# Stick-breaking attention with the queries on the partitions: sigmoids from the banks and a running product scanned backwards

### Which function is being tuned?

```python
for i in range(S // Q_BLOCK):                       # 4 blocks of 128 queries
    q0, q1 = i * Q_BLOCK, (i + 1) * Q_BLOCK
    z = jnp.einsum('bqhd,bkhd->bhqk', q[:, q0:q1], k[:, :q1]) * scale
    strict = tk[None, :] < tq[:, None]              # keys before the query
    log_fail = jnp.where(strict, jax.nn.log_sigmoid(-z), 0.0)
    between = lax.cumsum(log_fail, axis=-1, reverse=True) - log_fail
    a = jnp.where(strict, jnp.exp(jax.nn.log_sigmoid(z) + between), 0.0)
    outs.append(jnp.einsum('bhqk,bkhd->bqhd', a, v[:, :q1]))
```

### What was edited?

The keys go to the free dimension and the **queries** to the partitions. A step is now one block of 128 queries (`i`, 0 to 3) of a pair of heads (`c`, 0 to 7): 32 steps, `STICK_STEPS`, each with L = 128 (i + 1) keys for both heads, one head in either half of the 128 rows. A step goes through five pieces of work:

- PE: the scores of both heads, L columns each, in banks 0 and 1 or 2 and 3.
- ACT: two sigmoids over 2 L elements, straight from the banks: of -z into `FAIL` (three buffers in `XN`, with a column of zeros behind each), and of z into `CHANCE` (four buffers).
- DVE: for each head one `tensor_tensor_scan` in place over `FAIL`, from the last key to the first: the state is multiplied by the element, then the maximum is taken with a row of `LAST_DIAGONAL`, which is one at the query's own key and zero elsewhere. Then one product of `CHANCE` with the scan's result shifted by one key.
- PE: 2 (i + 1) transposes into banks 4 and 5; ACT: one copy of 2 L elements to `A_TURNED`; three rounds after the scores (`STICK_AHEAD`).
- PE: the values, 2 (i + 1) products of 128 columns, the two heads by turns in the two halves of bank 6 or 7, one round later; ACT: the bank's copy to `HT` after a pair's last step.

The clamp, Exp, Ln, maximum, sums over keys and GpSimd's selects are gone, and so are the constants `neg_ge` (its room of 128 columns stays, as `room`) and `neg_ones` (its 128 columns leave the table of constants). SP waits for 32 steps in place of 16 heads.

```diff
+        STICK_STEPS = SB_HEADS // 2 * T
+        STICK_AHEAD = 3
+        FAIL = [xn_flat[:, 2 * STICK_PAD * n:2 * STICK_PAD * (n + 1)].rearrange("p (m n) -> p m n", m=2) for n in range(3)]
+        CHANCE = [SCR[:, 1024 * n:1024 * (n + 1)].rearrange("p (m n) -> p m n", m=2) for n in range(4)]
+        A_TURNED = [SCR[:, 4096 + 1024 * n:4096 + 1024 * (n + 1)] for n in range(2)]
...
# SP
-                        sp.wait_ge(o_full, SB_HEADS)
+                        sp.wait_ge(o_full, STICK_STEPS)
...
# PE
+                    for r in range(STICK_STEPS + STICK_AHEAD + 1):
+                        if r < STICK_STEPS:
+                            c, i = divmod(r, T)
+                            if r >= 2:
+                                pe.wait_ge(chance_ready, r - 1)
+                            for m in range(2):
+                                rows = slice(HD * m, HD * (m + 1))
+                                last = pe.matmul(stick_scores(r)[:, m, :], QT[rows, c, i * P:(i + 1) * P], KT[rows, c, 0:P * (i + 1)], start=True, stop=True)
+                            last.then_inc(z_full, 1)
+                        s = r - STICK_AHEAD
+                        if 0 <= s < STICK_STEPS:
+                            pe.wait_ge(a_ready, s + 1)
+                            if s:
+                                pe.wait_ge(a_copied, s)
+                            for kt in range(s % T + 1):
+                                for m in range(2):
+                                    last = pe.transpose(STICK_TURNED[:, (2 * kt + m) * P:(2 * kt + m + 1) * P], CHANCE[s % 4][:, m, kt * P:(kt + 1) * P], ident)
+                            last.then_inc(a_turned, 1)
+                        s = r - STICK_AHEAD - 1
+                        if s >= 0:
+                            c, i = divmod(s, T)
+                            pe.wait_ge(a_copied, s + 1)
+                            if i == 0 and c >= 2:
+                                pe.wait_ge(o_drained, c - 1)
+                            for kt in range(i + 1):
+                                for m in range(2):
+                                    last = pe.matmul(PS[HD * m:HD * (m + 1), 6 + c % 2, i * P:(i + 1) * P], V[:, kt, (2 * c + m) * HD:(2 * c + m + 1) * HD],
+                                                     A_TURNED[s % 2][:, (2 * kt + m) * P:(2 * kt + m + 1) * P], start=kt == 0, stop=kt == i, skip_group_check=True)
+                            last.then_inc(o_full, 1)
...
# ACT
+                    for r in range(STICK_STEPS + STICK_AHEAD + 2):
+                        if r < STICK_STEPS:
+                            L = P * (r % T + 1)
+                            act.wait_ge(z_full, r + 1)
+                            if r >= 3:
+                                act.wait_ge(a_ready, r - 2)
+                            elif r == 0:
+                                act.wait_ge(fail_padded, 1)
+                            act.activation(FAIL[r % 3][:, :, S - L:S], stick_scores(r), ACT.Sigmoid, scale=-1.0).then_inc(fail_ready, 1)
+                            if r >= 4:
+                                act.wait_ge(a_turned, r - 3)
+                            act.activation(CHANCE[r % 4][:, :, 0:L], stick_scores(r), ACT.Sigmoid).then_inc(chance_ready, 1)
+                        s = r - STICK_AHEAD
+                        if 0 <= s < STICK_STEPS:
+                            L = 2 * P * (s % T + 1)
+                            act.wait_ge(a_turned, s + 1)
+                            if s >= 2:
+                                act.wait_ge(o_full, s - 1)
+                            act.copy(A_TURNED[s % 2][:, 0:L], STICK_TURNED[:, 0:L]).then_inc(a_copied, 1)
+                        s = r - STICK_AHEAD - 2
+                        if s >= 0 and s % T == T - 1:
+                            c = s // T
+                            act.wait_ge(o_full, s + 1)
+                            act.copy(HT[:, c, :], PS[:, 6 + c % 2, :]).then_inc(o_drained, 1)
...
# DVE
+                    for n in range(3):
+                        last = dve.memset(FAIL[n][:, :, S:S + 1], 0.0)
+                    last.then_inc(fail_padded, 1)
+                    settle(dve.memset(LAST_DIAGONAL[:, 0:S - P], 0.0))
+                    settle(dve.tensor_copy(LAST_DIAGONAL[:, S - P:S], ident))
+                    for s in range(STICK_STEPS):
+                        L = P * (s % T + 1)
+                        back = slice(S - 1, S - 1 - L if L < S else None, -1)
+                        fail, chance = FAIL[s % 3], CHANCE[s % 4][:, :, 0:L]
+                        dve.wait_ge(fail_ready, s + 1)
+                        for m in range(2):
+                            last = dve.tensor_tensor_scan(fail[:, m, back], fail[:, m, back], LAST_DIAGONAL[:, back], 0.0, ALU.mult, ALU.max)
+                        settle(last)
+                        dve.wait_ge(chance_ready, s + 1)
+                        dve.tensor_tensor(chance, chance, fail[:, :, S - L + 1:S + 1], ALU.mult).then_inc(a_ready, 1)
```

More of the change, by code:

```diff
@@ L103, in shape_constants @@
         "before": (p < c),
-        "neg_ge": -1.0 * (p >= c),
+        "room": np.zeros((P, P)),
         "ones": np.ones((P, P)),
-        "neg_ones": -np.ones((P, P)),
         "gla_cum": -1.0 / 16 * (same & (p <= c)),
@@ L679, in group_stored, with stick_scores @@
             eng.wait_ge(mod_stored[g % 2], 16 * (g // 2 + 1))
[L681 to L690, removed]
+        STICK_STEPS = SB_HEADS // 2 * T
+        STICK_AHEAD = 3
+        LAST_DIAGONAL = const("alibi")
+        STICK_PAD = S + 1
+        xn_flat = XN.rearrange("p t n -> p (t n)")
+        FAIL = [xn_flat[:, 2 * STICK_PAD * n:2 * STICK_PAD * (n + 1)].rearrange("p (m n) -> p m n", m=2) for n in range(3)]
+        CHANCE = [SCR[:, 1024 * n:1024 * (n + 1)].rearrange("p (m n) -> p m n", m=2) for n in range(4)]
+        A_TURNED = [SCR[:, 4096 + 1024 * n:4096 + 1024 * (n + 1)] for n in range(2)]
+        def stick_scores(s):
+            return PS[:, 2 * (s % 2):2 * (s % 2) + 2, 0:P * (s % T + 1)]
+        STICK_TURNED = PS[:, 4:6, :].rearrange("p b n -> p (b n)")
         def soft_plan(stage):
@@ L1808, in silu_piece @@
                     settle(pool.tensor_tensor(gate, gate, PR[:, t, C_CB + cols.start:C_CB + cols.stop], ALU.mult))
[L1810 to L1815, removed]
             def store_group(g):
@@ L1863, in _ @@
                     rstd(T * GH, GDV, 1e-6, group_rstd)
[L1864 to L1871, removed]
                 if stage.kind == "experts":
@@ L2076, in _ @@
                 if stage.kind == "stick":
[L2077 to L2086, removed]
-                        dve.tensor_tensor(E_BUF[g % 2], E_BUF[g % 2], stick_view(g)[:, 0:STICK_W], ALU.max).then_inc(sp_raw, 1)
-                        if g + 1 < SB_HEADS:
-                            clamp(g + 1)
-                        if g % 2 and g >= 3:
-                            c = g // 2 - 1
-                            dve.wait_ge(o_full, 2 * c + 2)
-                            dve.tensor_copy(HT[:, c, :], PS[:, 6 + c % 2, :]).then_inc(o_drained, 1)
-                    c = SB_HEADS // 2 - 1
-                    dve.wait_ge(o_full, SB_HEADS)
-                    dve.tensor_copy(HT[:, c, :], PS[:, 6 + c % 2, :]).then_inc(o_drained, 1)
+                    for n in range(3):
[13 more added lines that the diff above has]
+                        dve.tensor_tensor(chance, chance, fail[:, :, S - L + 1:S + 1], ALU.mult).then_inc(a_ready, 1)
                 if stage.kind == "otrans":
```

11 lines of the change are left out of this document (5 added, 6 removed).

### What did one profiled run look like?

The page is one execution under the profiler, slowest core; times in us unless marked ns, Lnnn a source line. Parts: engine busy times, 40 slices in busy tenths (PEclk is TensorE's granted clock), DMA queues, the critical chain, the costliest instruction groups (busy, mean ns, idle before and its releaser), DMA issues.

```text
span 2872.8 us, 34774 instructions
## 1 busy us (share of the span) xinstructions
PE 2412.6 (84%) x13016; PEld 1574.1 (55%) x13016; DVE 1069.6 (37%) x1818; ACT 683.6 (24%) x1263; POOL 333.1 (12%) x682
## 2 busy tenths in 40 slices
PE   4988687877778898999687878777997899998797
PEld 3864474443334686554443434435886665886664
DVE  3237633222222422322432222225337625237524
ACT  3124410000000313551000000004316304216312
POOL 0000102212111000210122112120003000003000
PEclk9999778999999999999799999999998699998699
DMA  5249556999998331004599999994230021220010
GB/s 224 88 176 370 218 205 277 420 420 419 421 420 368 148 118 61 0 7 198 229 420 420 420 420 419 419 404 166 88 108 1 1 103 39 88 92 16 1 74 37
DMA packets 132153, 612.22 MB, mean 213 GB/s; under 512 B 28132, under 2 KB 28166, under 8 KB 72282
## 3 DMA queue, kind: packets, MB, share of 16 engines
q1 hardware_dynamic: 114064, 579.27, 50.2%
q0 software_dynamic: 11456, 16.88, 1.6%
q10 hardware_dynamic: 6544, 14.85, 1.3%
HBM read 604.57 MB, written 26.26 MB: 220 GB/s over the span
## 4 chain that ended last, share of the span: by engine, by line
PE 51%; DMA 30%; DVE 10%; ACT 5%; issue 3%; ACTq 1%; SPq 1%; POOL 0%; POOLq 0%; DVEq 0%
DMA normed_by_feature<-in_expert_w_up 28%; PE banks L1000 8%; PE banks L1002 8%; PE banks L1001 8%; PE banks L1238 5%; PE banks L1173 4%; PE banks L1028 2%; PE banks L1256 2%; DVE normed_by_token L2410 1%; PE banks L957 1%; PE banks L1099 1%; PE banks L1303 1%; DVE weight_ring_rounded L1945 1%; PE banks L1342 1%; DMA normed_by_feature<-y_rows 1%
## 5 line engine op out<-in xcount | busy, mean ns | idle before, releaser
L1238 PE MATMUL banks<-weight_ring,scratch 128*64 128x256 f32 x3264 | 396.3, 388 | 120.8 <-DMA weight_ring<-in_expert_w_gate 78.4
L1238 PEld LDWEIGHTS banks<-weight_ring,scratch 128*64 128x64 f32 x3264 | 227.1, 138 | 316.4 <-DMA weight_ring<-in_expert_w_gate 115.5
L1000 PE MATMUL banks<-weight_ring_rounded,scratch_rounded 128*128 128x512 f32 x704 | 278.1, 395 | 12.9 <-issue 8.8
L1002 PE MATMUL banks<-weight_ring_rounded,scratch_rounded 128*128 128x512 f32 x704 | 276.2, 392 | 0.0
L1001 PE MATMUL banks<-weight_ring_rounded,ormed_by_feature_rounded 128*128 128x512 f32 x704 | 275.8, 392 | 0.0
L2268 DVE TENSOR_SCALAR scratch<-scratch 128x256 f32<-128x256 f32 x68 | 20.0, 294 | 573.6 <-ACT scratch L1645 573.6
L1945 DVE TENSOR_TENSOR weight_ring_rounded<-weight_ring,weight_ring_rounded 128x4096 fp32r<-128x4096 f32 x30 | 132.7, 4424 | 222.8 <-ACT weight_ring_rounded L1456 222.8
L1238 PE MATMUL banks<-normed_by_feature,scratch 128*64 128x256 f32 x1088 | 130.8, 384 | 38.0 <-DMA normed_by_feature<-in_expert_w_up 38.0
L1000 PEld LDWEIGHTS banks<-weight_ring_rounded,scratch_rounded 128*128 128x128 f32 x704 | 133.3, 189 | 45.8 <-issue 14.2
L1456 ACT CAST weight_ring_rounded<-weight_ring 128x4096 fp32r<-128x4096 f32 x30 | 108.3, 3618 | 186.5 <-DMA weight_ring<-in_diff_w_in 64.5
L1002 PEld LDWEIGHTS banks<-weight_ring_rounded,scratch_rounded 128*128 128x128 f32 x704 | 133.2, 189 | 28.2
(11 more groups left out here) (344 smaller groups left out, 3644.2 us busy)
## 6 DMA issues: line engine op xcount, KB each, us to landing
weight_ring<-in_expert_w_gate SPq DMA_DIRECT2D x136, 1024.0 KB, 27.2
weight_ring<-in_expert_w_up SPq DMA_DIRECT2D x68, 1024.0 KB
weight_ring<-in_expert_w_down SPq DMA_DIRECT2D x68, 1024.0 KB, 27.6
normed_by_feature<-in_expert_w_up SPq DMA_DIRECT2D x68, 1024.0 KB
normed_by_token<-in_expert_w_down SPq DMA_DIRECT2D x68, 1024.0 KB, 27.8
weight_ring<-in_ada_w SPq DMA_DIRECT2D x20, 2048.0 KB, 12.3
weight_ring<-in_w_in SPq DMA_DIRECT2D x12, 2048.0 KB, 8.2
weight_ring<-in_diff_w_in SPq DMA_DIRECT2D x6, 2048.0 KB, 8.6
```

Source lines behind the costliest of these rows:

```text
L1000: pe.matmul(out_ap, left_high, right_high, start=k == 0, stop=False)
L1002: last = pe.matmul(out_ap, left_high, right_low, start=False, stop=k == KD - 1)
L1238: last = pe.matmul(PS[ROWS * half:ROWS * (half + 1), 1 + n // 2, 0:HIDDEN // 2], XGT[:, j, h, :], w[:, j, HIDDEN // 2 * half:HIDDEN // 2 * ...
```

### How fast was the old version?

| what | before |
|---|---|
| runs, median (lowest to highest) | 2869.92 us (2869.02 to 2873.38) |
| profiled execution: time, span | 2874.8 us, 2872.8 us |
| TensorE busy, mean granted clock | 2412.6 us (84%), 0.938 |
| VectorE, ScalarE, GpSimd busy | 1069.6, 683.6, 333.1 us |
| transfers | 612.22 MB, mean 213 GB/s |

### What happened to the run time?

Faster: a run takes 3.3% less time than it did.

| what | before | after |
|---|---|---|
| runs, median (lowest to highest) | 2871.65 us (2869.02 to 2874.98), 4 runs | 2777.61 us (2773.17 to 2778.28), 4 runs |
| ratio after / before, 95% interval | | 0.9671 (0.9655 to 0.9686) |
| profiled execution: time, span | 2874.8, 2872.8 us | 2777.05, 2775.2 us |
| `stick`, first scores to first product of `attn_out` | 175.8 us | 79.1 us |
| TensorE's mean granted clock | 0.938 | 0.938 |

The change makes the kernel 94.0 us faster, where 2869.92 - 2779 = 91 was forecast (2869.92 was the median of three of the runs before). Of the 97.6 us between the two profiled spans, 175.8 - 79.1 = 96.7 lie in the one stage.

What follows compares the result with a forecast made beforehand. Bound: a ring through three engines, 10.44 us a head. New stage: DVE 80.1 + filling 1.0 + draining 3.8 = 84.9 us against 175.8, 90.9 less: median 2779 us. Own range 2766 to 2795; wider range 2763 to 2804.

Steps and rivals of the forecast that it cites:

- the ring: In old `stick`, scores, clamp, Exp, load, Ln, load, Exp wait on each other in turn: 10.44 us a head.
- DVE's sum: In new `stick`, DVE's scans and product: 9.67 us a pair, 77.3 for eight, 80.1 us after dividing by 0.965.
- The overlap of neighbouring instructions: On DVE in new `stick`, instructions that don't wait overlap by 0.05 us, once a step: 0.20 a pair.
- No row shows a scan: Claim that the profile prices no DVE scan; bounds 1.046 and 6.33 ns an element, 2.09 taken.
- rival 1: In `stick`, the scan goes at the product's 1.046 ns an element: stage 78.8 us, 68 with ACT's overlaps; chance 0.12.
- rivals 4 and 5: `stick`'s scan costs 3 to 6.3 ns an element, chance 0.06; or over 6.4, making the kernel slower, chance 0.03.
- The table load "at nothing": Load before `stick`'s first sigmoid, hidden by ACT's idle time: costs nothing, 1.3 us if done only behind the wait.
- The filling: Start of new `stick` until DVE runs: first scores 0.5, a sigmoid 0.37, waits 0.1, together 1.0 us.
- Draining: End of `stick` after DVE's last product: transposes 1.1, copy 1.02, values 1.6, waits 0.1, together 3.8 us.
- gaps on ACT that end with DVE: Sign in new `stick` that the forecast is right: ACT's idle gaps end when DVE finishes; no size given.
- rival 2: TensorE sits at its lower clock level in `stick`: stage 138 us, median 2832, or 110 and 2804; chance 0.07.
- rival 3: In `stick`, sigmoid and copy can't share a table, two loads a step: stage 164 us, median 2858; chance 0.03.

### Why was the prediction right?

**What bounded the kernel** was read rightly: a ring of ACT, DVE and TensorE's scores, not TensorE's share. The loads, taken out, give time; TensorE's sums, taken out, give none. What the prediction didn't say is how near TensorE's work stood behind the ring, 9.18 against 10.44 us a head. The change gains 96.7 us because it takes away that too: 8.53 us for two heads, as the run without the scan and with one sigmoid shows it.

**DVE's sum** was 9.67 us a pair and 80.1 us with the loss to waits; DVE ran from 1117.50 to 1191.53, 74.0 us, 6.1 less. The scan was right, 2.08 ns an element against 2.09. Two terms were mis-sized. The overlap of neighbouring instructions was counted once a step and at 0.05; two scans of 512 take 2.34 us together, where one takes 1.208, so 0.08, and each step has such places twice. And the loss was 1.5%, not the 3.5% taken from the second block's attention: DVE is busy 72.9 of those 74.0 us. Of the 6.1 us the overlap makes 4.4, together with instructions that are 0.1 us a pair shorter than reckoned, and the loss 1.7.

**"No row shows a scan" was wrong.** The kernel before has one, in `route`; this is its row in the timeline of DVE before.

```profile
427.98 0.23 DVE L2205 TENSOR_TENSOR_SCAN scratch<-constants,scratch 128x32 f32<-128x32 f32 x1
```

With the 0.15 us fixed that the prediction took, (0.23 - 0.15) / 32 is 2.5 ns an element, rough for so short a row, but it would have spoken against the product's pace (rival 1) and put away the dear scan and the slower one (rivals 4 and 5), 0.21 of the chances together. The Trainium skill (DVE: opcode table, instruction layouts, handler registers and perf-mode slots, section Datapath and trigger behaviour) has the scan at half throughput. The trace agrees: 2.08 ns against the product's 1.046.

**The table load "at nothing" was wrong.** ACT was idle, as the prediction said, but the load waited with the first sigmoid for `fail_padded`. The filling took 1.75 us, not 1.0; the run with the early load took 0.73 of it away. The price that the prediction named for that case, 1.3, is the load's own length; 0.73 is what it cost.

**Draining** took 1191.53 to 1194.80, 3.3 us against 3.8: transposes and copy took the 1.1 and 1.02 us forecast, the 16 values 1.0 in place of 1.6.

**ACT and TensorE.** ACT was busy 64.92 / 8 = 8.1 us a pair with the load, against 8.93 without the overlaps; rival 1 had named the overlaps and I left them out of the main sum, which did no harm. TensorE was busy 70.53 / 8 = 8.8, and 8.53 as a chain, against 8.3. Missed was the ring of the two, 9.15 us a pair, which has no row in the prediction: I had looked at each engine's sum and at the new waits one by one, but left out that TensorE's transposes wait for ACT's copy of the step before (`a_copied`), and so missed the round of scores, two sigmoids, a copy and transposes. One sign that the prediction asked for, gaps on ACT that end with DVE, did not come: behind the table load, ACT's gaps in the stage end with TensorE, 8.0 us at scores and 5.0 at transposes, as its groups above begin to show. Rival 1's 68 us could therefore not have come: with a scan in one pass the stage still takes 77.2.

**The other rivals.** TensorE kept a clock of 0.98 (rival 2); sigmoid and copy share a table (rival 3). The Trainium skill (ScalarE: Activation LUTs, section What ACT_TABLE_LOAD costs) gives 1283 ns for a load and a drain of some 1380 beside it. The trace has the 1283 ns, and the sigmoid starts 0.01 us behind it (1115.72 + 1.28 against 1117.01): no drain is seen.

**The sum.** The stage came out 5.8 us under the forecast, the profiled execution 6.9 under 2783.9, but the median only 1.4 under 2779. The profile of before lay 4.9 us over its median and the one of after 0.6 under its own, and the prediction had taken the 4.9 off. So the total is nearer than its terms: two misses of 4 to 6 us cancel, which is luck. The stage itself missed by 7%, the three misses above together: 6.1 less on DVE, 0.75 more in filling, 0.5 less in draining. The lower end of the forecast's own range, 2766, does not follow from the conditions beside it: 77.3 + 1.0 + 3.1 = 81.4 us is 2775.5.

### What carries over to other kernels?

When a ring goes, look for the next limit with every engine's sum and with every ring that the new order makes; here three stood within 8% of each other, so easing DVE's or ACT's part alone bought 2 us or less. Search the whole trace for an operation before calling it unpriced: a single short row elsewhere is better than two far bounds. Buffers that let steps overlap are part of the gain: with one in place of three, 34 of the 97 us went back, at a lower TensorE clock (0.83). And before work goes to GpSimd, see what DVE does beside it.

### What I had not expected of the hardware

- DVE gained nothing by GpSimd's work beside it: 1348 ns in place of 692 for a difference of 512 elements. GpSimd's own 1.87 us began during a scan, which kept its time (1202 and 1208 ns). At the four lengths GpSimd ended 0.19, 0.41, 0.63 and 0.83 us behind the scans, about in step with its elements, as if it too had run through them only then; that part of its time was such a wait is not shown, since no run has this instruction without the scans.
- With nine of TensorE's ten products of the running sum taken out, its granted clock in the stage fell from 0.95 to 0.64, and the stage took 22.7 us longer.
- A table load stood behind a separate wait of its instruction although ACT was idle: in the kernel after, the first sigmoid has two waits, and its load started when the one for DVE had come.
